# SyncE issues the gate weights ahead of three tables, and the rows of the two late norms ahead of the output projection's weights

**Profiler page.** How to read it: one execution, slowest core, us unless ns; L and a number is a source line. 1 busy time by engine, 2 the same in 40 slices (tenths; PEclk the granted TensorE clock), 3 DMA queues, 4 the chain that set the end, 5 groups by cost and what they waited for, 6 DMA issues and landing times.

```text
span 891.8 us, 13944 instructions; the slowest of 8 cores (874.8 to 891.8 us)
## 1 busy us (share of the span) xinstructions
PE 835.6 (94%) x6028; PEld 734.9 (82%) x6028; DVE 420.7 (47%) x542; ACT 338.5 (38%) x449; POOL 49.1 (6%) x40
## 2 busy tenths in 40 slices
PE   6999999999999999989998999997999997569996
PEld 6999999999999999979877999994675764246653
DVE  4432333323333232248455543555543318669996
ACT  4422222222222221135345232324536327548873
POOL 0000000000000000007000000000013203200000
PEclk9999999999999999998999999999999999879999
DMA  8542232333333333321637221217868826989990
GB/s 216 181 133 86 81 82 86 95 95 96 95 96 95 95 96 95 101 90 48 171 108 238 95 96 59 85 48 215 211 218 263 302 94 210 261 288 323 341 359 26
DMA packets 28805, 133.10 MB, mean 149 GB/s; under 512 B 5100, under 2 KB 10732, under 8 KB 14792
## 3 DMA queue, kind: packets, MB, share of 16 engines
q1 hardware_dynamic: 26152, 123.03, 44.8%
q0 software_dynamic: 2592, 9.18, 3.4%
HBM read 130.77 MB, written 1.43 MB: 148 GB/s over the span
## 4 chain that ended last, share of the span: by engine, by line
PE 84%; DMA 8%; DVE 3%; SPq 2%; ACT 1%; issue 1%; POOL 0%; ACTq 0%
PE ps L354 59%; PE ps L377 14%; DMA ln_rows<-in_ln 3%; PE ps L1327 2%; DMA w_raw<-in_gr 2%; PE ps L1287 2%; DVE w_lo L322 1%; DMA w_raw<-in_kr 1%; SPq L494 1%; PE ps L1215 1%; ACT w_hi L319 1%; PE ps L1162 1%; PE ps L1251 1%; DMA w_raw<-in_wo 1%; PE ps L1206 1%; DMA w_raw<-in_up 1%
## 5 line engine op out<-in xcount | busy, mean ns | idle before, releaser
L322 DVE TENSOR_TENSOR w_lo<-w_raw,w_hi 128x1024 fp32r<-128x1024 f32 x170 | 209.4, 1243 | 213.3 <-ACT w_hi L319 213.0
L319 ACT CAST w_hi<-w_raw 128x1024 fp32r<-128x1024 f32 x176 | 182.7, 1047 | 254.4 <-PE ps L354 206.9
L354 PE MATMUL ps<-xh,w_hi 128*128 128x258 f32 (+1 forms) x1152 | 238.1, 288 | 13.4 <-DVE w_lo L780 8.0
L354 PE MATMUL ps<-xl,w_hi 128*128 128x258 f32 (+1 forms) x1152 | 234.7, 285 | 0.0
L354 PE MATMUL ps<-xh,w_lo 128*128 128x258 f32 (+1 forms) x1152 | 234.7, 285 | 0.0
L354 PEld LDWEIGHTS ps<-xh,w_hi 128*128 128x128 f32 x1152 | 180.9, 192 | 15.1 <-DVE xl L777 8.0
L354 PEld LDWEIGHTS ps<-xl,w_hi 128*128 128x128 f32 x1152 | 181.6, 192 | 0.0
L354 PEld LDWEIGHTS ps<-xh,w_lo 128*128 128x128 f32 x1152 | 180.6, 191 | 0.0
L354 PE MATMUL ps<-hh,w_hi 128*128 128x258 f32 x352 | 71.1, 283 | 0.0
L354 PE MATMUL ps<-hh,w_lo 128*128 128x258 f32 x352 | 71.0, 283 | 0.0
L354 PE MATMUL ps<-hl,w_hi 128*128 128x258 f32 x352 | 71.0, 283 | 0.0
(11 more groups left out here) (240 smaller groups left out, 728.1 us busy)
## 6 DMA issues: line engine op xcount, KB each, us to landing
w_raw<-in_up SPq DMA_DIRECT2D x27, 1024.0 KB, 6.6
w_raw<-in_down SPq DMA_DIRECT2D x17, 1024.0 KB, 6.3
w_late<-in_up SPq DMA_DIRECT2D x15, 1024.0 KB, 15.4
w_late<-in_down SPq DMA_DIRECT2D x6, 1024.0 KB, 16.9
w_raw<-in_ka SPq DMA_DIRECT2D x4, 1024.0 KB, 6.3
w_raw<-in_qa SPq DMA_DIRECT2D x4, 1024.0 KB, 7.0
w_raw<-in_va SPq DMA_DIRECT2D x4, 1024.0 KB, 7.1
w_raw<-in_vr SPq DMA_DIRECT2D x4, 1024.0 KB, 5.2
```

Source lines behind the costliest of these rows:

```text
L319: nc.scalar.copy(high, raw).then_inc(hi_split, 1)
L322: nc.vector.tensor_tensor(low, raw, high.bitcast(F32), ALU.subtract).then_inc(lo_split, 1)
L354: mm = nc.tensor.matmul(ps[:, bank + half, 0:c.stop - c.start], a, m[:, c], start=first and pas == 0, stop=last and pas == 2)
```

**Timings so far.**

| | before |
|---|---|
| times of 3 runs | 887.0, 890.53, 892.47 us |
| span of the profiled execution, slowest core (core 3) | 891.8 us |
| spans of the 8 cores | 874.8 to 891.8 us |
| TensorE busy | 835.6 us (94%) |
| VectorE busy | 420.7 us (47%) |
| ScalarE busy | 338.5 us (38%) |
| moved by DMA | 133.10 MB, mean 149 GB/s |
| chain that ended last: TensorE / DMA | 84% / 8% |
| of that, DMA of `ln_rows` / of gr | 3% / 2% |

**Task.**

```python
def swiglu(x, w_gu, w_down):
    a, u = jnp.split(x @ w_gu, 2, axis=-1)
    return (jax.nn.silu(a) * u) @ w_down

def ffn_sublayer(x, w_gu, w_down, g, b):
    return layer_norm(ALPHA * x + 0.5 * swiglu(x, w_gu, w_down), g, b)

def ret_post(o, gr):
    B, T = o.shape[:2]
    return rms_norm(o).reshape(B, T, RET_WIDTH) * jax.nn.silu(gr.astype(jnp.float32))

def merge_sublayer(x, oa, ob, ga, gb, w_pa, w_pb, w_o, g, b):
    m = jax.nn.sigmoid(ga) * (oa @ w_pa) + jax.nn.sigmoid(gb) * (ob @ w_pb)
    return layer_norm(ALPHA * x + m @ w_o, g, b)

# reference(): x -> ffn_sublayer -> qa, ka, va, qr, kr, vr, gr, ga, gb = split(x @ w_in)
#   oa = diff_post(diff_attention(qa, ka, va)); ob = ret_post(retention(qr, kr, vr), gr)
#   x -> merge_sublayer(x, oa, ob, ga, gb, ...) -> ffn_sublayer
```

**Change tried.** In the queue of SyncE, the last load of gr and the first two loads of ga stand ahead of the wait for the last piece of vr and of the three tables, instead of behind them. Further on, the four loads of wo stand behind the four transfers of `ln_rows` and their three waits, instead of ahead of them. Nothing else is changed.

```diff
             load(sp, "va")
             load(sp, "vr")
-            load(sp, "gr", 0, 6)
+            load(sp, "gr")
+            load(sp, "ga", 0, 4)
 
             done(sp, FIRST["gr"] - 1)
             const_load(sp, flat(decay[:]), "decay", late_in)
             const_load(sp, bias_dec[:], "bias_dec", late_in)
             sp.dma_start(state_in[:], io["state"].rearrange("h d e -> d h e")).then_inc(late_in, 16)
-            load(sp, "gr", 6)
-            load(sp, "ga")
+            load(sp, "ga", 4)
...
             load(sp, "wb", 3 * LOAD)
             load(sp, "wa")
-            load(sp, "wo")
             sp.wait_ge(d_kept, 1)
             sp.wait_ge(out_stored, 16 * 4)
             done(sp, FIRST["wa"] - 1)
             for i in range(4):
                 sp.dma_start(ln_rows[0:NQ, i], io["ln23"][i:i + 1].broadcast_to([NQ, D])).then_inc(table_in, 16)
+            load(sp, "wo")
             sp.wait_ge(t_turned, 4)
             load(sp, "up2", 2 * LOAD, 4 * LOAD)
```

**Predicted.** TensorE was taken as busy nearly all the time, with two transfers in the chain that ended last. Gains of 6 us (gates) and 3.8 us (8.8 less 5, `ln_rows`) made 9.8: 890.5 to 881 us, range 875 to 888.

**Effect.** The edit cost 0.67% of the run time.

The changed kernel takes 896.76 us in the median of 17 runs, the kernel before 890.53 us in as many beside them: ratio 1.0067, 95% interval 1.0052 to 1.0083. It is slower by some 6 us where 9.8 us of gain were forecast, and outside the range.

The account below looks back on a forecast made before the run.

Parts of the forecast that it names:

- `ln_rows`, issued some 14 us sooner, is there when the norm wants it: In the norm: issued ahead of wo, `ln_rows` arrives in time, ending VectorE's 8.83 us wait; 8.8 us gained.
- took 5 us back for wo weights that come later: At the wo loads, sharing the queue with `ln_rows`: later weights cost 5 us, leaving 3.8 us of gain there.
- The prediction's strongest way to the other side: At wo: `ln_rows`' flight holds wo back, 15 us instead of 5, eating both gains; 891 us; within 1% given 0.42.
- The other half of the change was to gain 6 us: At the gates: gr issued some 10 us earlier, ahead of the tables, removes ScalarE's 6.37 us idle; 6 us counted.
- The prediction had put this load down as due only about when it is needed, at no cost: In the attention: a later ga load behind the tables is due only about then; no us deducted.

**Why the prediction was wrong.**

The main cause: `ln_rows`, put ahead of wo, delays the wo weights by more than its own wait was worth, because its transfers stand on 4 of the 16 DMA engines and every wo load has to get past them there. With only `ln_rows` moved ahead of wo the kernel took 895.74 us against 891.17 (ratio 1.0048), with the whole change 896.76 against 890.53 (1.0067). Between the sample's attention and the norm, in the mean of the eight cores, the first wo matmul came 14.1 us later, the wo matmuls took 0.8 us more, and the norm behind them came 10.0 us sooner: together the 4.9 us by which that stage grew. In the mean of the runs that the ratio uses, the span of a core grew by 5.2 us, so this stage is nearly the whole loss.

Point by point:

- That `ln_rows`, issued some 14 us sooner, is there when the norm wants it: right. VectorE's wait for it went from 10 us to none on every core.
- The prediction took 5 us back for wo weights that come later, as the price of sharing the queue with `ln_rows` (1.1 MB), for part of which there was room: this is the step that failed. wo began 14.1 us later; ScalarE's wait for its weights rose from 5.0 to 16.9 us. Bytes do not make up most of that. With the same rows loaded to 64 and to 4 partitions separately, at the same place in the queue, wo began only 4.0 us later than in the kernel before, the wait was 6.7 us and the time 886.34 us. So what bytes and issues cost was near the 5 us, and the other 10.1 us came from the layout of the transfer: it goes to 68 partitions, and while its last rows and the wo rows behind them were all that moved, four packets were under way at a time, at a DMA share of 0.27 and 106 GB/s. The Trainium skill, DMA: Bandwidth & Descriptors, in the section Why a DMA increments its semaphore by 16 and not by 1, says that a transfer is put on the largest number of engines up to 16 that divides its outer sizes; that is 4 for 68 and 16 for 64. The four packets and the share of 0.27 agree. The sign was in the trace before: 1.1 MB took 25.17 us, where 1 MB of wo took 7.04. It was read as a full queue.
- The slow clock behind the new pause was no term of the prediction. TensorE's first eleven wo matmuls ran at half the clock after 14.18 us without work, for about 2 us more.
- The prediction's strongest way to the other side named the cause, that `ln_rows` holds wo back by its own long flight, by 15 us instead of 5. As a mechanism it was right, and near in size: the first wo load took 13.6 us longer to land (20.62 instead of 7.04). Its time of 891 us was too low because it still held 6 us of gain from the gates, and it was taken for the less likely case.
- The other half of the change was to gain 6 us: the last gr load, issued ahead of the three tables, would no longer keep ScalarE waiting 6.37 us. That was wrong too. With the gate loads moved alone the kernel took 891.91 us, ratio 1.0014. The gr load did go out 12 us sooner, and the wait for it went. It came back further on. The third ga load, now right behind the tables, took 16 us to land (issued at 615.52, used at 631.97 us), and ScalarE waited 5.73 us for it on the slowest core of the changed kernel. The prediction had put this load down as due only about when it is needed, at no cost. Then SyncE, which issues in order, took 17.2 us over the stores of keys and values ahead of gb (619.53 to 636.74 us), against 7.7 before (627.23 to 634.93), and gb was late too. All waits for the three gates' weights together were 3.1 us before and 5.2 with the gate loads moved alone. Besides, the 6.37 us was that of the slowest core of one execution; the mean over the cores was 3.1, and three of the eight waited 1.3 us or less.

Open: why the issue of these stores takes longer when it comes earlier, 12.6 us instead of 7.5 in the mean of the eight cores. The runs show that it does, behind the tables and the two ga loads, and do not take it apart.

**What to carry to other kernels.**

Before a transfer is moved in a queue, look at how long it takes for its bytes beside its neighbours, and at the share of DMA engines while it is in flight alone: one that stands on a few engines is to be spread before it is moved, since it holds up what is issued behind it. Here 64 and 4 partitions instead of 68 gave 1.3% in the old order, and the new order was slower than the old one with either layout. And a wait for one load in a steady stream was not gained here by moving its neighbours behind the next load: look for the load that then stands behind them, and read the wait on all cores before it is put into the sum.

**What the runs showed of the hardware.**

- Four transfers of 272 KB to 68 partitions, ahead of wo, took 16.5 us from their first packet to their last (743.7 to 760.2 us); the same bytes in transfers to 64 and to 4 partitions, in the old order, took 6.9 us (760.1 to 766.9).
- With only their last rows and the wo rows behind them left, four packets were under way at a time, at 0.27 share and 106 GB/s; with the queue full it was 16 or 17.
- A full-width load behind them in the same queue landed after 20.62 us instead of 7.04, and for the last 5 us of that no more than about a quarter of the DMA engines was at work.
- Eight issues of these rows, to 64 and to 4 partitions, cost SyncE half a us each, 4.4 us ahead of wo.
- After 14.18 us without matmuls TensorE's granted clock was at its lower level, and the eleven matmuls behind the pause started 0.43 us apart instead of 0.23.
